# Expert stage: weights fetched in rows of 8 KB by pairs of tiles, a ring of 12 split tiles, and later fixed places for the other steps of ScalarE and VectorE

### What does this kernel compute?

```python
def expert_block(args):
    xblk, e = args                      # 128 token rows, the number of one expert
    h = jax.nn.silu(xblk @ w_gate[e]) * (xblk @ w_up[e])
    return h @ w_down[e]
yb = lax.map(expert_block, (xb, block_e)).reshape(P, D)
y = yb * row_w[:, None]
return jax.ops.segment_sum(y, row_tok, num_segments=N + 1)[:N]
```

### Which lines change?

- A chunk pair: `expert_weights` views a matrix so that partition p of a pair of chunks holds rows 2p and 2p+1 of 256 neighbouring rows, 8 KB in one piece. SyncE issues one DMA of 1 MB for two chunks; a slot of the raw ring is now a pair, and the wait before an issue is for the low parts of both old chunks (before gate 6, for four, and then none before up 0). `phase_route` loads its first 12 chunks in six such DMAs.
- The rows of x and h must match: `paired` makes TensorE's transposes read every second column of `xb` and `hs`.
- Each tile is still split and counted by itself; the loops of ScalarE and VectorE go in steps of two.
- `RING` = 12, `AHEAD` = 4: `ORDER` is gate 4 to 7, up 0 to 7, gate 0 to 3 of the next block, down 0 to 7. Four chunks are split and multiplied ahead of the loop, and they are split ahead of x.
- The places: store of y at 7, silu at 11, first half of x at 13, h at 17, hh and hl at down 3 (`i` = 19). h is transposed after gate 1 of the next block (two of four chunks). The second half of x is transposed after down 0 and not after down 4, into the bank `pu[0]`.
- Room: `sg` goes (silu is written into `hs`), `xin` goes (x is loaded into `res`), and `tok` of layer 0 is a tensor of its own, so that `rows` is free before the experts.

```diff
@@ -815,7 +815,6 @@
         gate = sb("gate", [P, D])
-        xin = sb("xin", [P, NX, D]) if x_src is not None else None
         md, nm, junk = sb("md", [P, 2, D]), sb("nm", [P, D]), sb("junk", [P, D])
...
@@ -842,8 +841,8 @@
                                      ).then_inc(gate_in, 16)
-                        if xin is not None:
-                            sp.dma_start(xin[:], x_src.rearrange("(t p) d -> p t d", p=P)).then_inc(x_in, 16)
+                        if x_src is not None:
+                            sp.dma_start(res[:], x_src.rearrange("(t p) d -> p t d", p=P)).then_inc(x_in, 16)
                 for v in range(2):
...
@@ -1028,9 +1026,9 @@
                 weights = expert_weights(a, layer)
-                for c in range(RAW):
-                    sp.dma_start(raw[:, c], weights[c // KT][0, :, c % KT, :]).then_inc(w_in, 16)
-                sp.wait_ge(w_in, 16 * RAW)
+                for c in range(RAW // 2):
+                    sp.dma_start(raw[:, 2 * c:2 * c + 2], weights[c // (KT // 2)][0, :, c % (KT // 2)]).then_inc(w_in, 16)
+                sp.wait_ge(w_in, 8 * RAW)
             @block.gpsimd
...
@@ -1149,12 +1147,17 @@
-RAW, RING = 12, 8
-AHEAD = 3
+RAW, RING = 12, 12
+AHEAD = 4
 def expert_weights(a, layer):
-    return [a[n][layer].rearrange("e (k p) n -> e p k n", p=P) for n in ("moe_w_gate", "moe_w_up", "moe_w_down")]
+    return [a[n][layer].rearrange("e (k p r) n -> e p k r n", p=P, r=2) for n in ("moe_w_gate", "moe_w_up", "moe_w_down")]
+def paired(v, k):
+    return v[:, (k // 2) * 2 * P + k % 2:(k // 2 + 1) * 2 * P:2]
 def phase_experts(nc, a, scr, ident, layer, table, raw):
...
@@ -1173,11 +1176,12 @@
         wh, wl = sb("wh", [P, RING, D], F32R), sb("wl", [P, RING, D], F32R)
-        xb, sg, hs, yb = sb("xb", [P, D]), sb("sg", [P, D]), sb("hs", [P, D]), sb("yb", [P, D])
+        xb, hs, yb = sb("xb", [P, D]), sb("hs", [P, D]), sb("yb", [P, D])
         xh, xl = sb("xh", [P, KT, P], F32R), sb("xl", [P, KT, P], F32R)
         hh, hl = sb("hh", [P, KT, P], F32R), sb("hl", [P, KT, P], F32R)
         pg, pu, pd, pT = banks("pg", 2), banks("pu", 2), banks("pd", 2), banks("pT", 2)
-        raw_in = [sem(f"raw_in{i}") for i in range(RAW)]
+        xT = [pT[0], pu[0]]
+        raw_in = [sem(f"raw_in{i}") for i in range(RAW // 2)]
         x_in, x_t, x_hi, x_lo = sem("x_in"), sem("x_transposed"), sem("x_hi"), sem("x_lo")
...
@@ -1207,22 +1211,20 @@
                     which, k, nxt = ORDER[i]
-                    if k > 0:
-                        first_next = i + 1 < NCH and ORDER[i + 1][1] == 0
-                        sp.wait_ge(lo, b * NCH + place(i) + (2 if first_next else 1))
+                    if (which, k) != (UP, 0):
+                        sp.wait_ge(lo, b * NCH + place(i) + (4 if (which, k) == (GATE, KT - 2) else 2))
                     slot = place(i) % RAW
-                    sp.dma_start(raw[:, slot], weights[which][bass.ds(experts[nxt], 1), :, k, :]
-                                 .rearrange("o p n -> (o p) n")).then_inc(raw_in[slot], 16)
-                for i in range(RAW - AHEAD, NCH):
+                    sp.dma_start(raw[:, slot:slot + 2], weights[which][bass.ds(experts[nxt], 1), :, k // 2]
+                                 .rearrange("o p r n -> (o p) r n")).then_inc(raw_in[slot // 2], 16)
+                for i in range(RAW - AHEAD, NCH, 2):
                     load(0, i, (0, 1))
                 def body(b):
                     experts = [sp.value_load(table[0:1, bass.ds(b + n, 1)], min_val=0, max_val=NE - 1)
                                for n in range(2)]
-                    for i in range(NCH):
+                    for i in range(0, NCH, 2):
                         load(b, i, experts)
...
@@ -1234,8 +1236,8 @@
                     for k in range(4):
-                        last = pe.transpose(pT[half][:, k * P:(k + 1) * P],
-                                            xb[:, (4 * half + k) * P:(4 * half + k + 1) * P], ident[:])
+                        last = pe.transpose(xT[half][:, k * P:(k + 1) * P],
+                                            paired(xb, 4 * half + k), ident[:])
                     last.then_inc(x_t, 1)
...
@@ -1276,14 +1278,14 @@
                             transpose_x(0)
-                        if (which, k, nxt) == (GATE, AHEAD - 2, 1):
+                        if (which, k, nxt) == (GATE, AHEAD - 3, 1):
                             for half in range(2):
                                 pe.wait_ge(h_ok, b * 2 + half + 1)
                                 for kk in range(4):
                                     last = pe.transpose(pT[half][:, kk * P:(kk + 1) * P],
-                                                        hs[:, (4 * half + kk) * P:(4 * half + kk + 1) * P], ident[:])
+                                                        paired(hs, 4 * half + kk), ident[:])
                                 last.then_inc(h_t, 1)
-                        if (which, k) == (DOWN, 4):
+                        if (which, k) == (DOWN, 0):
                             transpose_x(1)
...
@@ -1301,21 +1303,22 @@
                 def split_hi(b, c):
-                    act.wait_ge(raw_in[c % RAW], b * (16 * NCH // RAW) + 16 * (c // RAW + 1))
-                    act.wait_ge(used, b * NCH + c + 1)
-                    act.activation(wh[:, c % RING], raw[:, c % RAW], ACT.Copy).then_inc(hi, 1)
+                    act.wait_ge(raw_in[c % RAW // 2], b * (16 * NCH // RAW) + 16 * (c // RAW + 1))
+                    for r in range(2):
+                        act.wait_ge(used, b * NCH + c + r + 1)
+                        act.activation(wh[:, c % RING + r], raw[:, c % RAW + r], ACT.Copy).then_inc(hi, 1)
                 def x_hi_part(n, half):
                     act.wait_ge(x_t, n)
-                    act.activation(xh[:, 4 * half:4 * half + 4].rearrange("p k c -> p (k c)"), pT[half][:, :],
+                    act.activation(xh[:, 4 * half:4 * half + 4].rearrange("p k c -> p (k c)"), xT[half][:, :],
                                    ACT.Copy).then_inc(x_hi, 1)
+                for c in range(0, AHEAD, 2):
+                    split_hi(0, c)
                 for half in range(2):
                     x_hi_part(half + 1, half)
                 act.dma_start(xb[:], xs[1]).then_inc(x_in, 16)
-                for c in range(AHEAD):
-                    split_hi(0, c)
                 act.wait_ge(d_set, 2)
...
@@ -1329,19 +1332,19 @@
                 def body(b):
-                    for i in range(NCH):
-                        split_hi(b, place(i))
-                        if i == 3:
+                    for i in range(1, NCH, 2):
+                        split_hi(b, place(i - 1))
+                        if i == GATE_END + 4:
                             store(b)
-                        if i == GATE_END + 4:
+                        if i == GATE_END + 8:
                             act.wait_ge(used, b * NCH + RING + place(GATE_END) + 1)
                             for half in range(2):
-                                act.activation(sg[:, half * H:(half + 1) * H], pg[half][:, :], ACT.Silu).then_inc(sg_ok, 1)
-                        if i == UP_MID + 3:
+                                act.activation(hs[:, half * H:(half + 1) * H], pg[half][:, :], ACT.Silu).then_inc(sg_ok, 1)
+                        if i == UP_MID + 6:
                             act.wait_ge(used, b * NCH + RING + place(UP_MID) + 1)
                             x_hi_part(b * 2 + 3, 0)
-                        if i == at[DOWN, 2, 0]:
+                        if i == at[DOWN, 3, 0]:
                             for half in range(2):
...
@@ -1363,33 +1366,34 @@
                 def split_lo(b, c):
-                    dve.wait_ge(hi, b * NCH + c + 1)
-                    dve.tensor_tensor(wl[:, c % RING], raw[:, c % RAW], f(wh[:, c % RING]), ALU.subtract
-                                      ).then_inc(lo, 1)
+                    for r in range(2):
+                        dve.wait_ge(hi, b * NCH + c + r + 1)
+                        dve.tensor_tensor(wl[:, c % RING + r], raw[:, c % RAW + r], f(wh[:, c % RING + r]),
+                                          ALU.subtract).then_inc(lo, 1)
                 def x_lo_part(n, half):
                     dve.wait_ge(x_hi, n)
                     part = xh[:, 4 * half:4 * half + 4].rearrange("p k c -> p (k c)")
-                    dve.tensor_tensor(xl[:, 4 * half:4 * half + 4].rearrange("p k c -> p (k c)"), pT[half][:, :],
+                    dve.tensor_tensor(xl[:, 4 * half:4 * half + 4].rearrange("p k c -> p (k c)"), xT[half][:, :],
                                       f(part), ALU.subtract).then_inc(x_lo, 1)
+                for c in range(0, AHEAD, 2):
+                    split_lo(0, c)
                 for half in range(2):
                     x_lo_part(half + 1, half)
-                for c in range(AHEAD):
-                    split_lo(0, c)
                 def body(b):
-                    for i in range(NCH):
```

(24 more changed lines are left out.)

### What does the profiler show before the change?

The page is one execution under the profiler, slowest core; times in us unless marked ns, Lnnn a source line. Parts: engine busy times, 40 slices in busy tenths (PEclk is TensorE's granted clock), DMA queues, the critical chain, the costliest instruction groups (busy, mean ns, idle before and its releaser), DMA issues. The chain is left out here.

```text
span 2234.4 us, 29601 instructions
## 1 busy us (share of the span) xinstructions
PE 1917.6 (86%) x8577; PEld 1537.4 (69%) x8577; DVE 1556.2 (70%) x1845; ACT 1130.4 (51%) x1415; POOL 172.0 (8%) x215
## 2 busy tenths in 40 slices
PE   6699999999697499999999991788399999999992
PEld 1478787777586378787877871567287787878782
DVE  4775748485424488888889895224388889888885
ACT  4222221313311377787777772222277777777783
POOL 0013132232100100000000001000100000000002
PEclk9699999999797699999999995898599999999996
DMA  9364747565632699999999983130699999999994
GB/s 340 131 209 145 257 119 251 158 212 163 236 96 91 232 369 370 388 368 378 380 368 387 367 324 131 48 114 16 240 370 366 390 368 386 369 388 366 388 370 155
DMA packets 194657, 603.53 MB, mean 270 GB/s; under 512 B 21911, under 2 KB 33319, under 8 KB 193980
## 3 DMA queue, kind: packets, MB, share of 16 engines
q1 hardware_dynamic: 170474, 519.66, 62.1%
q10 hardware_dynamic: 13540, 46.16, 5.3%
q0 software_dynamic: 10608, 37.28, 5.1%
HBM read 550.03 MB, written 52.99 MB: 270 GB/s over the span
## 5 line engine op out<-in xcount | busy, mean ns | idle before, releaser
L1367 DVE TENSOR_TENSOR moe_wl<-raw,moe_wh 128x1024 fp32r<-128x1024 f32 x774 | 893.7, 1220 | 73.4 <-ACT moe_wh L1307 73.2
L1307 ACT ACTIVATE moe_wh<-raw 128x1024 fp32r<-128x1024 f32 x774 | 751.1, 1051 | 41.7 <-issue 20.3
L324 PE MATMUL moe_pd<-moe_wh,moe_hh 128*128 128x512 f32 x512 | 206.0, 402 | 43.2 <-DVE moe_hl L1396 43.2
L324 PE MATMUL moe_pg<-moe_wh,moe_xh 128*128 128x512 f32 x524 | 208.8, 398 | 6.0 <-DVE moe_wl L1367 6.0
L324 PE MATMUL heads_pj<-heads_wh,hTh 128*128 128x512 f32 (+1 forms) x512 | 198.5, 388 | 13.7 <-DVE heads_rt L733 7.6
L326 PE MATMUL moe_pg<-moe_wh,moe_xl 128*128 128x512 f32 x524 | 206.3, 394 | 0.0
L325 PE MATMUL moe_pg<-moe_wl,moe_xh 128*128 128x512 f32 x524 | 206.1, 393 | 0.0
L324 PE MATMUL moe_pu<-moe_wh,moe_xh 128*128 128x512 f32 x512 | 202.4, 395 | 0.0
L326 PE MATMUL moe_pd<-moe_wh,moe_hl 128*128 128x512 f32 x512 | 200.0, 391 | 0.0
L325 PE MATMUL moe_pd<-moe_wl,moe_hh 128*128 128x512 f32 x512 | 199.7, 390 | 0.0
L326 PE MATMUL moe_pu<-moe_wh,moe_xl 128*128 128x512 f32 x512 | 199.5, 390 | 0.0
(11 more groups left out here) (261 smaller groups left out, 2932.0 us busy)
## 6 DMA issues: line engine op xcount, KB each, us to landing
raw<-in_moe_w_gate_dram SPq DMA_DIRECT2D x262, 512.0 KB, 6.5
raw<-in_moe_w_up_dram SPq DMA_DIRECT2D x256, 512.0 KB, 5.4
raw<-in_moe_w_down_dram SPq DMA_DIRECT2D x256, 512.0 KB, 7.4
head_raw<-in_w_mod_dram SPq DMA_DIRECT2D x80, 512.0 KB, 4.5
moe_xb<-xs_scr ACTq DMA_DIRECT2D x36, 512.0 KB, 5.3
ys_scr<-moe_yb ACTq DMA_DIRECT2D x34, 512.0 KB, 7.3
head_raw<-in_ret_w_in_dram SPq DMA_DIRECT2D x32, 512.0 KB, 5.1
xs_scr<-heads_zero POOLq DMA_DIRECT2D x25, 512.0 KB, 7.3
```

Of the source, the lines that this page charges most:

```text
L324: pe.matmul(out, lhs[0], rhs[0], start=start, stop=False)
L1307: act.activation(wh[:, c % RING], raw[:, c % RAW], ACT.Copy).then_inc(hi, 1)
L1367: dve.tensor_tensor(wl[:, c % RING], raw[:, c % RAW], f(wh[:, c % RING]), ALU.subtract).then_inc(lo, 1)
```

### What were the times without the change?

| | before |
|---|---|
| median of 3 runs (lowest to highest), us | 2236.39 (2236.26 to 2238.34) |
| the profiled execution's own time, us | 2236.08 |
| its span, from the first to the last instruction, us | 2234.4 |
| TensorE busy, share of the span | 86% |
| VectorE busy | 70% |
| ScalarE busy | 51% |
| mean granted TensorE clock | 0.93 |
| bytes moved by DMA | 603.53 MB |

### What was expected?

TensorE was taken to bound the experts with 34.6 us of work a block plus a 1.52 us stop; 2236.1 - 48.6 - 1.5 = 2186.0 us, 2186.3 for the median, given as 2187. The 8-in-10 range was 2178 to 2215 us.

### Did it help?

The kernel now needs 2.5% less time.

The changed kernel takes 2182.65 us (median of 4 runs, 2179.86 to 2183.89) against 2237.36 us, a ratio of 0.9754 with a 95% interval of 0.9737 to 0.9771. The forecast was 2187 us. The profiled execution took 2182.65 us with a span of 2181.0 us, 53.4 us less than before.

The account below looks back on a forecast made before the run.

Parts of the forecast that it names:

- the sum: The profiled execution's time less the forecast gains: 2236.1 - 48.6 - 1.5 = 2186.0 us.
- The stop goes: TensorE's 1.52 us wait for hl at each block's first down chunk vanishes: 48.6 us gained over 32 blocks.
- Cover 1.36 us, one split 1.15 us, 1.0 us to spare: Two more-cover and earlier-hl edits at down 0 give 2.5 us together against a stop of 1.52 us.
- It is late since it is held back: hl comes late in each block because x half 1, transposed behind down 4, holds VectorE back.
- Ring of 12: nothing: The larger ring of split tiles removes no wait that TensorE sees; it costs only room.
- Loads of 1 MB in 8 KB rows: Paired weight loads: 394 GB/s needed, 96% of 410; pairing's lost slack taken as covered, no gain or loss.
- Rival A: DMA becomes the bound in the expert blocks: 2212 us, or 2235 with no change; chance 0.17.
- Strided transposes: Sixteen step-of-two weight loads a block on TensorE: nothing to 2.2 us a block, taken at nothing.
- rival C: Strided transposes cost 0.14 us more each, 2258 us; slower than before above 95 ns; chance 0.08 with other losses.
- The sign that was to refute C: TensorE's weight loads of lines 1237 and 1283 at 140 ns in the profile after.
- The ends: Expert stages' first chunk 2.1 us earlier, one extra gate chunk 1.36 us: -1.5 us over two layers.
- The slices: Profile page slices 14 to 24 and 29 to 39, read as the expert stages, move 366 to 390 GB/s.

Follow-up runs that it names:

- e5: The changed kernel with each 1 MB DMA as two 4 KB rows per partition and plain-column transposes of x and h: 2172.55 us.
- e6: The changed kernel with only the transposes of x and h reading plain columns (output wrong, for timing only): 2174.84 us.
- e3: The kernel before with AHEAD = 4, h transposed behind gate 1 of 4, and split counts between x half 0, h and hl kept: 2192.9 us.
- e2: The kernel before with hh and hl moved one split earlier, behind down 1 and not down 2: 2200.44 us.
- e10: The changed kernel with hh and hl two splits later, behind down 5 and not down 3: 2222.54 us.
- e1: The kernel before with only the second half of x transposed behind down 0 and not down 4: 2232.66 us.
- e9: The changed kernel with the second half of x transposed behind down 4 again: 2222.71 us.
- e4: The changed kernel with RING = 8 and not 12: 2178.97 us.
- e12: The kernel of e5 with one 512 KB DMA for each chunk and not one of 1 MB for two: 2175.39 us.
- e7: The changed kernel with ScalarE and VectorE doing x before splitting the first four chunks: 2189.94 us.

### Why was the prediction right, and where it was not?

The direction, the range and the main mechanism (a stop at the first down chunk, taken away by cover and by an earlier place) hold; 2187 was 4.4 us too high. Of these, 1.0 us is the step from the sum, 2186.0, to the median and its rounding up; the other 3.3 us are a gain of the stop set 1.6 too high, ends of the stages set 4.6 too small (their -1.5 us came out as 53.15 - 47.0 = 6.1), and 0.2 us elsewhere. Point by point:

- *The stop goes, 32 x 1.52 = 48.6 us.* The period fell by 1.47 us, 47.0 us in all. Two errors nearly cancel, and that the sum is so near is in part luck. Freed of the stop, a block of plain transposes takes 34.49 us (e5, e6), 1.68 less than before and not 1.52; the strided loads take 0.21 back. Of the 0.16 us, 0.10 is the first matmul behind the stop, which the prediction left out: in before the next one starts 0.33 us behind it (829.96 and 830.29) and not 0.23. Where the other 0.06 us come from stays open.
- *Cover 1.36 us, one split 1.15 us, 1.0 us to spare.* Measured 1.39 (e3), 1.14 (e2) and 1.0 (e10). These sizes held.
- *"It is late since it is held back" by x half 1.* Wrong, by e1. The working below that sentence used the fixed places, and so the sum was not hurt. The 172.4 us of ScalarE's waiting pointed at nothing that set the time. Its other half is true: the later places need the early x half 1 (e9, 40 us).
- *Ring of 12: nothing.* So it was (e4).
- *Loads of 1 MB in 8 KB rows: taken as covered, no gain or loss.* So it was for both parts (e5, e12). Rival A fell: ScalarE has no wait for `raw` in after, in e5 or in e12. The 358 GB/s of the Trainium skill's page "DMA: Bandwidth & Descriptors" ("Specifications") did not bind in these runs, in which one core works; after moves up to 403 GB/s in a slice of 55 us.
- *Strided transposes: taken at nothing.* Mis-sized. A load went from 140 to about 207 ns, nearly half of the doubling that rival C priced. The sign that was to refute C, loads of 140 ns, did not come; the period did refute it. 0.21 us a block showed (e6), 32 x 0.21 = 6.8 us, or 0.21 / 16 = 13 ns for each transpose, far under C's 95 ns. Weight loads overlap the matmuls in the trace, so I read the rest as hidden behind the matmul ahead. The Trainium skill's page "SBUF — State Buffer" ("Door 1: The DMA port swizzle") has such a step at full rate; the trace doesn't agree, at least for these loads.
- *The ends, -1.5 us, with up to 1 us a layer kept for the clock.* Mis-sized, and the main reason for the 4.4 us. The wait shrank about as forecast (first matmul of the stage to first chunk: 7.45 to 5.26 us in layer 0, 8.47 to 6.05 in layer 1, where 2.1 us each were forecast). But the clock gave more: in layer 0, the first 14 matmuls took 6.05 us before (762.12 to 768.17) and 3.30 after, so 2.75 us; in layer 1, the first ten took 3.95 and 2.44 us, so 1.5 us. Together 4.3 us, where the range held up to 2. The mechanism differs too: the prediction has a later rise brought forward, while the windows show a clock that was up already and fell after the pause of 3 us, and did not fall after the shorter one.
- *The slices.* The prediction puts 366 to 390 GB/s at slices 14 to 24 and 29 to 39. The page has them at 15 to 23 and 30 to 39; 14, 24 and 29 lie at the edges of the stages, at 232, 324 and 240. Nothing in the sum rests on it.

Sum of what was measured: 47.0 + (2.19 + 2.75 - 1.36) + (2.42 + 1.51 - 1.36) = 53.15 us, against 53.2 us between the lengths of the stages and 53.4 us between the spans.

### What carries over to other kernels?

Where engines follow a written order, the stop of the bound engine is found by counting the instructions that stand between two points of meeting, not by the longest wait of the others: an engine that waits long at one place may just wait at the next. More cover and earlier places are cheap to try one by one; here one of them alone brought 43 of 55 us, while larger loads, longer rows and a deeper ring brought none. If a new data layout forces a stride on another engine, price that stride by itself.

### What did the runs show of the hardware?

- A 128x128 fp32 weight load with a step of two elements took 207 ns (after) against 140 ns (before, e5, e6), of which about 13 ns for each transpose reached the pace of TensorE.
- HBM to SBUF loads moved 410 GB/s in rows of 4 KB (before; 410 to 416 in e5) and 426 to 429 GB/s in rows of 8 KB (after) in windows of 4 us with a DMA share of 1.01 to 1.03.
- With a pause of 0.6 to 0.9 us ahead of the first chunk (after) TensorE's granted clock was 1.00 from the first chunk on; with one of 3.0 us (before, e7) it fell back from 1.00 to 0.50, for 3 to 6 us.
